# Token-major projections of a two-layer trunk: plain f32 products become three products of split halves, with the splits of h and of the first weight units moved ahead

## The chip, the cores and the metric

The kernel runs on one core of a Trainium2 chip. TensorE (PE) multiplies, VectorE (DVE) and ScalarE (ACT) do elementwise work, GpSimd (POOL) a little of it, and the sync engine (SP) issues the loads. PE's work shows in two rows of a profile: PE for the matmuls, PEld for the weight loads that go beside them. The metric is the device time of one launch in microseconds (us), lower is better.

## The reference, cut to what matters

Two layers run over 256 tokens (128 context, 128 latent) of width 1024. In each layer the normalised and modulated input `h` goes through one combined projection, four head groups read its columns, an output projection follows, and then a mixture of 32 experts, whose weights are the bulk of all bytes.

```python
hm = rms_norm(x, p['norm_mix_w']) * (1.0 + sc_m) + sh_m
# token_mixer(hm, p, cache):
split_at = [int(i) for i in np.cumsum(IN_SIZES)[:-1]]
a_qkv, a_z, a_dec, a_beta, r_qkv, r_g, n_qkv, s_bcx = jnp.split(h @ p['w_in'], split_at, axis=-1)
...
rq, rk, rv = [heads(a) for a in jnp.split(r_qkv, 3, axis=-1)]
nq, nk, nv = [heads(a) for a in jnp.split(n_qkv, 3, axis=-1)]
...
out = mixed @ p['w_out']
```

528 of the columns of `w_in` are wanted with tokens on the partitions: the 16 rates (`a_dec`, `a_beta`) and the values of retention and of neighbourhood attention (`rv`, `nv`, 256 each). They are the token-major projection. All others are made feature-major, in 12 units of 256 columns.

## The kernel before, in words

Five engines run their own instruction lists, and semaphores order them. Weights come through a ring of four slots (`ring`, also addressed as `ring_r` in the rounded type fp32r) in the order of the table `LOADS`: in layer 0 three `ADA` pieces, then `TOKW` (the 528 columns), then four `FEAT` pieces (three units each), and so on; in layer 1 `TOKW` goes to slot 0 and `FEAT` follows. The expert weights reuse the ring after the output projection has let go of it.

At the start of a layer ACT squares `x`, PE sums the squares (`norm_sum`) and fills time with `keep_busy`, ACT makes `rstd`, DVE scales, and `modulate(1)` finishes `h` in `hT`: ACT the first four 128-row tiles (`h_act`), DVE the last four (`h_dve`). Then, before the change:

- PE waits for all of `h` and makes the token-major projection in plain f32: for each half of the tokens 8 products of 512 columns (into banks 2 and 3), then 16 products of 16 columns for the rates (bank 4). A plain f32 product shows as two records in the trace.
- The feature-major units use a split: `high` is a value rounded to fp32r, `low` the rest, and a product is high·high + low·high + high·low, three fp32r products in place of one f32 product. ACT rounds `h` in one instruction (`ph_hi`) and the weights of a unit (`unit_high`, into `pw_hi`, two buffers), DVE subtracts (`h_lo`; `unit_low`, which writes the low half over the weights in the ring).
- DVE copies the token-major results out of PSUM first and makes the inputs of the gates, and only after that `h_lo` and the first `unit_low`.

PE's first unit waits for `h_lo` and for its `unit_low`. From then on each unit is 48 products, and ACT's copy of a finished unit out of PSUM marks its end. `free_of` says which drain frees a bank for a later unit. POOL clears `vp` (padded values) and the edges of `ub` at the start of a layer.

Of the kernel before, what the change touches and what calls it, by code (L numbers as in the profile page):

```python
# [28 lines left out]
P = 128  # L29
# [96 lines left out]
TOKCOLS = 16 + 2 * HEADS * HD  # L126
OUT_TILES = (4, 2, 2)
# [3 lines left out]
def layout(*parts):  # L131
# [30 lines left out]
    proj_mm=15, proj_act=10, proj_dve=5, conv_dve=1, silu_act=1, sc_dve=1,  # L162
    sp_in=1, sp_act=1, gates_dve=1,
    qk_sq=1, qk_mm=1, qk_rs=1, qk_dve=1, pad_act=1, pad_pool=1, gpad_act=1, gpad_pool=1, rope_mm=1, rope_dve=1, rpad_act=1, rpad_pool=1,
    p_hi=12, p_lo=12, zeroed=2, param_dma=16, param_big=16, x_new=4,
# [8 lines left out]
    h_hi=1, h_lo=1, route_oh=1, ht_mm=4, ht_act=4, rank_mm=1, flag=1, sel=4, selw=4,  # L174
# [5 lines left out]
def build_trunk(nc, src, dst):  # L180
    with ExitStack() as ctx:
# [115 lines left out]
        h_lo = hT_r[:]  # L297

# [53 lines left out]

        block = ctx.enter_context(nc.Block())
# [20 lines left out]
        def _(sp):  # L374
# [13 lines left out]
            def consumed(what, w, part):  # L388

                if what == ADA:  # L390
                    sp.wait_ge(sem["ada_mm"], ADA_TURN[w, part])
                elif what == TOKW:
                    sp.wait_ge(sem["proj_mm"], rise(w, "proj_mm", 3))
                elif what == FEAT:
                    sp.wait_ge(sem["proj_mm"], rise(w, "proj_mm", 3 * part + 6))
                else:
                    sp.wait_ge(sem["out_mm"], rise(w, "out_mm", part + 1))
# [58 lines left out]
        def _(pe):  # L456
# [9 lines left out]
            for l in range(DEPTH):  # L466
# [70 lines left out]
                for s in range(NS):  # L537
                    for k in range(KT):
                        last = mm(ps[:, proj_bank(2), 16 * s:16 * s + 16], hT[:, k, s * P:(s + 1) * P],
                                  slot[:, k * TOKCOLS:k * TOKCOLS + 16], start=k == 0, stop=k == KT - 1)  # L540
                last.then_inc(sem["proj_mm"], 1)

                free_of = {8: ("proj_dve", 1), 9: ("proj_dve", 2), 10: ("proj_dve", 3), 11: ("proj_act", 1),
                           12: ("proj_act", 2), 13: ("proj_act", 3), 14: ("proj_act", 4)}
                pe.wait_ge(sem["h_lo"], rise(l, "h_lo", 1))
                for v in range(12):
                    u = v + 3
# [16 lines left out]
                pe.wait_ge(sem["proj_dve"], rise(l, "proj_dve", 5))  # L564
# [418 lines left out]
        def _(act):  # L983
# [14 lines left out]
            for l in range(DEPTH):  # L998
                links = Links()

                logs_and_exps()
                for i in range(NORM_PARTS):
                    two = slice(2 * i, 2 * i + 2)
                    if l > 0:
                        act.wait_ge(sem["x_new"], rise(l - 1, "x_new", i + 1))
                    go(hT[:, two, :], xT[:, two, :], ACT.Square).then_inc(sem["norm_sq"], 1)
# [35 lines left out]
                inverse_rms(1)  # L1042
                if l == 0:
# [3 lines left out]
                act.wait_ge(sem["h_dve"], rise(l, "h_dve", 1))  # L1047
                act.wait_ge(sem["h_act"], rise(l, "h_act", 1))
                go(ph_hi, hT[:], ACT.Copy).then_inc(sem["h_hi"], 1)

                def unit_high(v):

                    i, cols = unit_slot(v)
                    slot = load_slot(FEAT, l, i - 1)
                    if v % 3 == 0:
                        act.wait_ge(slot_in[slot], load_landed(FEAT, l, i - 1))
                    if v > 1:
                        act.wait_ge(sem["proj_mm"], rise(l, "proj_mm", v + 2))
                    go(pw_hi[v % 2], tiles768(ring[slot][:], cols), ACT.Copy).then_inc(sem["p_hi"], 1)  # L1059

                def copy_unit(u, out, how=ACT.Copy):
# [15 lines left out]
                for v in range(3):  # L1077
                    act.wait_ge(sem["proj_mm"], rise(l, "proj_mm", v + 4))
                    go(raw[:, 2 * v:2 * v + 2, :, 1:129].rearrange("p m s t -> p (m s) t"),
                       bank(proj_bank(v + 3)).rearrange("p (m t) -> p m t", m=4), ACT.Copy).then_inc(sem["proj_act"], 1)  # L1080
                    unit_high(v + 2)
                copy_unit(6, A("natqk")[:, 0:512])
                unit_high(5)
                copy_unit(7, A("natqk")[:, 512:1024])
                unit_high(6)
                silus()
                copy_unit(8, zr, ACT.Silu)
                unit_high(7)
                copy_unit(9, A("retqk")[:, 0:512])
                unit_high(8)  # L1090
                copy_unit(10, A("retqk")[:, 512:1024])
                unit_high(9)
                copy_unit(11, zg, ACT.Silu)
# [5 lines left out]
                copy_unit(13, A("sx"))  # L1099
# [10 lines left out]
                act.wait_ge(sem["zeroed"], rise(l, "zeroed", 2))  # L1110
# [39 lines left out]
                act.wait_ge(sem["proj_mm"], rise(l, "proj_mm", 15))  # L1150
# [85 lines left out]
        def _(dve):  # L1236
# [4 lines left out]
            for l in range(DEPTH):  # L1241
# [14 lines left out]

                def modulate(n):
# [21 lines left out]
                modulate(1)  # L1279

                dve.wait_ge(sem["zeroed"], rise(l, "zeroed", 1))
                for s in range(NS):
                    dve.wait_ge(sem["proj_mm"], rise(l, "proj_mm", 1 + s))
                    v_in = bank(proj_bank(s)).rearrange("p (a i d) -> p a i d", i=2, d=HD)
                    v_out = vp[:, s].rearrange("p r j n -> p (r j) n")
                    copy(v_out[:, :, 0:HD], v_in[:, :, 0, :])
                    copy(v_out[:, :, P + HD:256], v_in[:, :, 1, :]).then_inc(sem["proj_dve"], 1)
                dve.wait_ge(sem["proj_mm"], rise(l, "proj_mm", 3))
                copy(gin, ps[:, proj_bank(2), 0:32].rearrange("p (s n) -> p s n", s=2)).then_inc(sem["proj_dve"], 1)
                dve.wait_ge(sem["proj_dve"], rise(l, "proj_dve", 3))  # L1290
                tt(spx[:, 0:16].rearrange("p (s n) -> p s n", s=2), gin[:, :, 0:8], bc(Q("dt_bias").unsqueeze(1), 2, 8), ALU.add)
                gam = param[:, PARAM["gamma_cols"].start:PARAM["gamma_rows"].stop]
                ts(spx[:, 16:28], gam, -1.0, None, ALU.mult).then_inc(chain_dve, 1)
                dve.wait_ge(chain_dve, links.next())
                stt(spa, spx, -1.0, spx, ALU.mult, ALU.max).then_inc(sem["sp_in"], 1)


                dve.wait_ge(sem["h_hi"], rise(l, "h_hi", 1))
                tt(h_lo, hT[:], ph_hi, ALU.subtract).then_inc(sem["h_lo"], 1)

                def unit_low(v):
# [5 lines left out]
                       ALU.subtract).then_inc(sem["p_lo"], 1)  # L1307

# [9 lines left out]
                for v in range(4):  # L1318
# [30 lines left out]
                dve.wait_ge(sem["proj_mm"], rise(l, "proj_mm", 13))  # L1349
                copy(A("sb"), bank(proj_bank(12))).then_inc(sem["proj_dve"], 1)  # L1350
                dve.wait_ge(sem["silu_act"], rise(l, "silu_act", 1))
                dve.wait_ge(sem["proj_mm"], rise(l, "proj_mm", 14))
# [3 lines left out]
                dve.wait_ge(sem["proj_mm"], rise(l, "proj_mm", 15))  # L1356
                dve.wait_ge(sem["proj_act"], rise(l, "proj_act", 10))
                tt(ub[:, :, :, 1:129].rearrange("p m s t -> p (m s) t"), bank(proj_bank(14)).rearrange("p (m t) -> p m t", m=4),
                   sxT.rearrange("p m s t -> p (m s) t"), ALU.mult).then_inc(sem["proj_dve"], 1)
                dve.wait_ge(sem["proj_dve"], rise(l, "proj_dve", 5))  # L1360
# [6 lines left out]
                dve.wait_ge(sem["zeroed"], rise(l, "zeroed", 2))  # L1367
# [307 lines left out]
        def _(pool):  # L1675
# [4 lines left out]
            for l in range(DEPTH):  # L1680
# [7 lines left out]
                G.memset(A("vp"), 0.0)  # L1688
                G.memset(ub[:, :, :, 0:130:129].rearrange("p m s t -> p (m s) t"), 0.0).then_inc(sem["zeroed"], 1)
# [3 lines left out]
                pool.wait_ge(sem["proj_mm"], rise(l, "proj_mm", 15))  # L1693
# [222 lines left out]
```

## Time and profile before

| | before |
|---|---|
| time, median of 3 runs | 1082.71 us (1080.81 to 1082.8) |
| the profiled execution, its own time | 1081.88 us |
| its span | 1079.8 us |
| PE busy | 898.5 us (83%) |
| DVE, ACT, POOL busy | 338.7, 217.0, 105.1 us |
| mean granted clock of PE | 0.935 |

The span is the time from the first to the last instruction of the profiled execution; its own time is 2.08 us longer. Busy PE time is the sum of modelled matmul durations that overlap, so the pace of matmuls is read from their starts, not from their durations.

### The profile page before, as it was taken

The numbers are of one execution on the slowest core, as the hardware profiler recorded it, in microseconds if no ns is written. First come the engines' busy times: TensorE is split into PE (matmuls) and PEld (weight loads), VectorE is DVE, ScalarE is ACT, GpSimd is POOL, SyncE is SP. The second block draws the span as 40 slices with busy tenths as digits, with TensorE's granted clock in tenths as the row PEclk, the third lists the DMA queues.
The fourth block names the chain that finished last, engine by engine and source line by source line (L and its number), as shares of the span: only waits on it lengthen the run. The fifth ranks groups of instructions, "written<-read, shape, count | busy, mean of one in ns | idle before, by whom it ended". The sixth has DMA issues, their size and how long they took to land.

```text
span 1079.8 us, 20471 instructions
## 1 busy us (share of the span) xinstructions
PE 898.5 (83%) x9320; PEld 677.1 (63%) x9320; DVE 338.7 (31%) x665; ACT 217.0 (20%) x382; POOL 105.1 (10%) x109
## 2 busy tenths in 40 slices
PE   4889998989999677767698999999999987766875
PEld 3479976878866444443446997677877744444542
DVE  0146465555142000000033647465613400000002
ACT  2324351212121000000040453321202200000000
POOL 0000021523001000000000002052500100000000
PEclk9889999999989988888998999999999888889888
DMA  9965386220387999999994356000409499999996
GB/s 381 425 261 213 139 344 256 81 78 9 128 344 308 421 421 422 421 422 420 418 432 188 118 234 244 5 2 7 158 1 404 173 422 421 421 420 422 421 421 254
DMA packets 33239, 299.05 MB, mean 277 GB/s; under 512 B 1792, under 2 KB 2048, under 8 KB 4992
## 3 DMA queue, kind: packets, MB, share of 16 engines
q1 hardware_dynamic: 32736, 296.67, 66.9%
q8 instruction: 75, 1.23, 0.5%
q0 software_dynamic: 416, 1.05, 0.3%
q14 instruction: 12, 0.10, 0.0%
HBM read 295.61 MB, written 2.10 MB: 276 GB/s over the span
## 4 chain that ended last, share of the span: by engine, by line
PE 55%; DMA 33%; DVE 7%; ACT 3%; issue 1%; POOL 0%; SPq 0%; DVEq 0%; POOLq 0%; ACTq 0%
DMA ring_all<-in_moe 31%; PE ps L879 8%; PE ps L814 5%; PE ps L558 4%; PE ps L560 4%; PE ps L559 4%; PE ps L668 4%; PE ps L480 3%; PE ps L534 3%; DMA ring<-in_ada_w 3%; PE ps L764 2%; PE ps L506 2%; PE ps L733 1%; PE ps L857 1%; PE ps L789 1%
## 5 line engine op out<-in xcount | busy, mean ns | idle before, releaser
L879 PE MATMUL ps<-ring_all,arena 128*32 128x256 f32 x2048 | 151.4, 462 | 98.6 <-DMA ring_all<-in_moe 97.4
L879 PEld LDWEIGHTS ps<-ring_all,arena 128*32 128x32 f32 x2048 | 82.1, 132 | 166.2 <-DMA ring_all<-in_moe 84.6
L558 PE MATMUL ps<-arena_r 128*128 128x256 f32 x384 | 109.9, 286 | 10.6 <-DVE ring_r L1306 10.6
L560 PE MATMUL ps<-arena_r,ring_r 128*128 128x256 f32 x384 | 110.3, 287 | 0.0
L559 PE MATMUL ps<-hT_r,arena_r 128*128 128x256 f32 x384 | 108.4, 282 | 0.0
L1641 DVE TENSOR_TENSOR arena<-ps,arena 128x256 f32<-128x256 f32 x16 | 6.8, 425 | 297.2 <-ACT arena L1216 297.2
L558 PEld LDWEIGHTS ps<-arena_r 128*128 128x128 f32 x384 | 74.0, 193 | 10.7 <-issue 10.7
L559 PEld LDWEIGHTS ps<-hT_r,arena_r 128*128 128x128 f32 x384 | 73.9, 193 | 0.0
L560 PEld LDWEIGHTS ps<-arena_r,ring_r 128*128 128x128 f32 x384 | 73.7, 192 | 0.0
L1306 DVE TENSOR_TENSOR ring_r<-ring,arena_r 128x2048 fp32r<-128x2048 f32 x24 | 54.8, 2291 | 56.5 <-ACT arena_r L1059 56.3
L480 PE MATMUL ps<-ring,condp 128*32 128x128 f32 x1536 | 55.1, 295 | 19.0 <-DMA ring<-in_ada_w 17.6
L1216 ACT ACTIVATE arena<-ps 128x256 f32<-128x256 f32 x16 | 6.1, 384 | 304.1 <-PE ps L879 304.1
L893 PE MATMUL ps<-ring_all,arena 128*32 128x512 f32 x512 | 58.6, 595 | 9.3 <-DVE arena L1645 7.8
L1742 POOL TENSOR_TENSOR arena<-arena,const 128x512 f32<-128x512 f32 x56 | 60.0, 1092 | 61.7 <-PE ps L668 25.1
L857 PEld LDWEIGHTS ps<-arena 128*128 128x128 f32 x512 | 58.4, 192 | 7.4 <-issue 7.4
L668 PE MATMUL ps<-arena 128*64 128x64 f32 x1664 | 56.0, 224 | 6.9 <-POOL arena L1742 4.8
L857 PE MATMUL ps<-arena 128*128 128x128 f32 x512 | 61.4, 278 | 0.1
L506 PE MATMUL ps<-const 128*128 128x512 f32 (+1 forms) x132 | 61.0, 594 | 0.0
L480 PEld LDWEIGHTS ps<-ring,condp 128*32 128x32 f32 x1536 | 44.6, 119 | 25.2 <-issue 17.5
L907 PE MATMUL ps<-arena 128*128 128x256 f32 x256 | 59.5, 386 | 0.0
L668 PEld LDWEIGHTS ps<-arena 128*64 128x64 f32 x1664 | 51.5, 138 | 12.7 <-POOL arena L1742 5.9
L907 PEld LDWEIGHTS ps<-arena 128*128 128x128 f32 x256 | 47.3, 190 | 19.2 <-ACT arena L1222 13.4
(276 smaller groups left out, 1102.5 us busy)
## 6 DMA issues: line engine op xcount, KB each, us to landing
ring_all<-in_moe SPq DMA_DIRECT2D x46, 4096.0 KB, 24.3
ring<-in_ada_w SPq DMA_DIRECT2D x16, 3072.0 KB, 11.0
ring<-in_w_feat SPq DMA_DIRECT2D x8, 3072.0 KB, 20.1
ring_all<-in_moe SPq DMA_DIRECT2D x4, 2048.0 KB, 22.3
ring<-in_w_tok SPq DMA_DIRECT2D x2, 2112.0 KB, 26.9
ring<-in_w_out SPq DMA_DIRECT2D x2, 2048.0 KB, 8.5
ring<-in_w_out SPq DMA_DIRECT2D x4, 1024.0 KB, 8.7
param<-in_param SPq DMA_DIRECT2D x2, 1280.0 KB, 17.2
```

The costliest lines, as they stand in the source:

```text
L480: last = mm(ps[j:j + 32, bank_in, column:column + P], condp[:, k, lead:lead + 32], slot[:, k * 768 + m * P:k * 768 + (m + 1) * P], start=u ...
L506: mm(ps[:, bank_out, cols], ident, const[:, cols], start=cols.start == 0, stop=True, skip_group_check=True)
L558: mm(out, hi, ph_hi[:, k, :], start=k == 0, stop=False)
L559: mm(out, hi, h_lo[:, k, :], start=False, stop=False)
L560: last = mm(out, low[:, k, tile], ph_hi[:, k, :], start=False, stop=k == KT - 1)
L668: last = mm(ps[part, out, h * P + HD * c:h * P + HD * (c + 1)], left[:, h, part], right[:, h, part], start=True, stop=True, tile_position= ...
L857: last = mm(ps[:, 5 + half, k * P:(k + 1) * P], ht[:, s, at:at + P], sel_cols[:, s, q * P:(q + 1) * P], start=s == 0, stop=s == 1)
L879: last = mm(ps[rows, 4, w * FF:(w + 1) * FF], xg[:, q % 2, k, rows], gate_rows(w, e, k), start=k == 0, stop=k == KT - 1, tile_position=(0, ...
L893: last = mm(ps[rows, 5 + half, :], act_t[:, kk * P + CAP * e:kk * P + CAP * (e + 1)], down_rows(kk, e, half), start=kk == 0, stop=kk == 1, ...
L907: last = mm(ps[:, f // 2, (f % 2) * TOK:(f % 2 + 1) * TOK], ysb[:, f * P:(f + 1) * P], sel_t[:, q % 2, :], start=q == 0 and f % 2 == 0, st ...
L1306: tt(tiles768(ring_r[slot][:], cols), tiles768(ring[slot][:], cols), pw_hi[v % 2], ALU.subtract).then_inc(sem["p_lo"], 1)
L1742: G.tensor_tensor(group(g, 6), group(g, 2), bc(levels[:, g, b, :].unsqueeze(1), HEADS, P), ALU.mult)\
```

## The change

The token-major projection becomes a split product too. ACT and DVE round the 528 columns into `tok_hi` (8 row tiles of 528, in a stretch of the arena that the units fill later), ACT the row tiles 0 to 3 in two instructions (`tok_high`, counted by `t_hi`), DVE the tiles 4 to 7 in one (`t_hi_late`). DVE subtracts in two instructions (`t_lo`), over the weights in the ring. PE makes high·high, then high·low weights, then low·high, with the columns cut in two pieces: 272 (rates and retention values) and 256. That is 96 fp32r products for each layer, into four banks, in place of 16 f32 products of 512 and 16 of 16 columns. `h` is rounded in four instructions of two tiles each, its low half made in two. DVE makes `h_lo` and the first two `unit_low` ahead of the copies out of PSUM. In layer 1 ACT's first `tok_high` stands between the squares of `x`, its second behind `rstd`, and DVE's `tok_high` ahead of `modulate(1)`; in layer 0 all stand behind `modulate(1)`. POOL clears the edges of `ub` only after the token-major products, as `tok_hi` covers them until then; the waits of DVE on `zeroed` follow. Banks and semaphore counts move by one unit.

```diff
+TOK_UNITS = 4
+TOK_CUT = (slice(0, 16 + HEADS * HD), slice(16 + HEADS * HD, TOKCOLS))
...
-                pe.wait_ge(sem["h_act"], rise(l, "h_act", 1))
-                pe.wait_ge(sem["h_dve"], rise(l, "h_dve", 1))
-
-                slot = weights_here(TOKW, l, 0)
+                def tok_mm(s, cut, k, h, weights, start=False, stop=False):
+                    cols = TOK_CUT[cut]
+                    return mm(ps[:, proj_bank(2 * s + cut), 0:cols.stop - cols.start], h[:, k, s * P:(s + 1) * P], weights[:, k, cols],
+                              start=start, stop=stop)
+
+                tok_lo = tok_rows(l, ring_r)
+                for k in range(KT):
+                    if k % 2 == 0:
+                        pe.wait_ge(sem["h_hi"], rise(l, "h_hi", k // 2 + 1))
+                        if k < 4:
+                            pe.wait_ge(sem["t_hi"], rise(l, "t_hi", k // 2 + 1))
+                        else:
+                            pe.wait_ge(sem["t_hi_late"], rise(l, "t_hi_late", 1))
+                    for s in range(NS):
+                        for cut in range(2):
+                            tok_mm(s, cut, k, ph_hi, tok_hi, start=k == 0)
+                for k in range(KT):
+                    if k % 4 == 0:
+                        pe.wait_ge(sem["t_lo"], rise(l, "t_lo", k // 4 + 1))
+                    for s in range(NS):
+                        for cut in range(2):
+                            tok_mm(s, cut, k, ph_hi, tok_lo)
+                pe.wait_ge(sem["h_lo"], rise(l, "h_lo", 2))
                 for s in range(NS):
-                    for k in range(KT):
-                        last = mm(bank(proj_bank(s)), hT[:, k, s * P:(s + 1) * P],
-                                  slot[:, k * TOKCOLS + 16:(k + 1) * TOKCOLS], start=k == 0, stop=k == KT - 1)
-                    last.then_inc(sem["proj_mm"], 1)
...
+                    for cut in range(2):
+                        for k in range(KT):
+                            last = tok_mm(s, cut, k, h_lo, tok_hi, stop=k == KT - 1)
+                        last.then_inc(sem["proj_mm"], 1)
...
+                def tok_high(part):
+
+                    two = slice(2 * part, 2 * part + 2)
+                    act.wait_ge(slot_in[load_slot(TOKW, l, 0)], load_landed(TOKW, l, 0))
+                    go(tok_hi[:, two, :], tok_rows(l, ring)[:, two, :], ACT.Copy).then_inc(sem["t_hi"], 1)
...
-                go(ph_hi, hT[:], ACT.Copy).then_inc(sem["h_hi"], 1)
+                for i in range(4):
+                    two = slice(2 * i, 2 * i + 2)
+                    if i == 2:
+                        act.wait_ge(sem["h_dve"], rise(l, "h_dve", 1))
+                    go(ph_hi[:, two, :], hT[:, two, :], ACT.Copy).then_inc(sem["h_hi"], 1)
```

How this moves instructions shows best in the lists of DVE and ACT. First DVE's list of layer 0, from the last instruction of `modulate(1)` to the first `unit_low`, before the change (`arena<-ps` are the values copied to `vp`, `state` and `comb` the gates' inputs, `hT_r` is the low half of h, `ring_r` a low half of weights):

```order
L1276 TENSOR_SCALAR hT<-hT,scale,adaT 128x128 [waits h_scaled,mod_scale]
L1286 COPY arena<-ps 128x4x64 [waits proj_mm,zeroed]
L1287 COPY arena<-ps 128x4x64
L1286 COPY arena<-ps 128x4x64 [waits proj_mm]
...
L1289 COPY state<-ps 128x32 [waits proj_mm]
L1291 TENSOR_TENSOR state<-state,param 128x16 [waits proj_dve]
...
L1295 SCALAR_TENSOR_TENSOR comb<-state 128x28 [waits chain_dve]
L1299 TENSOR_TENSOR hT_r<-hT,arena_r 128x2048 [waits h_hi]
L1306 TENSOR_TENSOR ring_r<-ring,arena_r 128x8x256 [waits p_hi] x4
```

And the same stretch in the change:

```order
L1317 TENSOR_SCALAR hT<-hT,scale,adaT 128x128 [waits h_scaled,mod_scale]
L1296 CAST arena_r<-ring 128x2112 [waits slot_in3]
L1340 TENSOR_TENSOR ring_r<-ring,arena_r 128x2112 [waits t_hi]
L1340 TENSOR_TENSOR ring_r<-ring,arena_r 128x2112 [waits t_hi_late]
L1344 TENSOR_TENSOR hT_r<-hT,arena_r 128x1024 [waits h_hi] x2
L1325 TENSOR_TENSOR ring_r<-ring,arena_r 128x8x256 [waits p_hi] x2
L1354 COPY state<-ps 128x16 [waits proj_mm,zeroed]
L1357 COPY arena<-ps 128x2x64
```

The low half of h and the first two units no longer stand behind copies that wait for the end of the token-major products (`proj_mm`); three instructions on the token-major weights stand ahead of them. In layer 1 the ACT list changes ahead of `rstd` as well; this is it in the change, from the squares of x (`hT<-xT`) to the first weight units (`arena_r<-ring 128x2048`):

```order
L1033 ACTIVATE hT<-xT 128x512 [waits x_new] x2
L1024 ACTIVATE arena_r<-ring 128x1056 [waits slot_in0]
L1033 ACTIVATE hT<-xT 128x512 [waits x_new] x2
L1046 ACTIVATE rstd<-ps 128x256 [waits norm_mm]
L1048 ACTIVATE rstd<-rstd 128x256 [waits chain_act]
L1024 ACTIVATE arena_r<-ring 128x1056 [waits slot_in0]
L1058 ACTIVATE hT<-hT,adaT,scale 128x128 [waits mod_scale,h_scaled]
...
L1084 ACTIVATE arena_r<-hT 128x512 [waits h_act]
...
L1084 ACTIVATE arena_r<-hT 128x512 [waits h_dve]
...
L1094 ACTIVATE arena_r<-ring 128x2048 [waits slot_in1]
```

Before, none of the two `arena_r<-ring 128x1056` was there, and one `arena_r<-hT 128x2048` that waited for both halves of `h` stood in the place of the four of 512.

## Rows read from the trace of the kernel before

**Rows 1.** The page's part 4: shares of the chain that ended last.

```profile
PE 55%; DMA 33%; DVE 7%; ACT 3%; issue 1%; POOL 0%; SPq 0%; DVEq 0%; POOLq 0%; ACTq 0%
```

**Rows 2.** That chain in layer 0: start us, us, what.

```profile
40.39 15.70 PE ps L534 x32
56.09 3.49 PE ps L539 x32
...
64.86 0.55 PE ps L558
65.42 0.21 PE ps L559
```

**Rows 3.** The same chain in layer 1.

```profile
558.86 3.19 ACT hT L1031 x8
...
562.33 13.97 PE ps L534 x32
576.30 3.49 PE ps L539 x32
...
585.07 0.55 PE ps L558
```

**Rows 4.** PE's timeline, both layers: start, us, engine line op.

```profile
36.49 1.96 PE L506 MATMUL ps<-const 128*128 128x512 f32 x4
...
70.28 0.28 PE L558 MATMUL ps<-arena_r 128*128 128x256 f32 x1
...
72.05 0.28 PE L558 MATMUL ps<-arena_r 128*128 128x256 f32 x1
...
556.54 5.31 PE L506 MATMUL ps<-const 128*128 128x512 f32 x12
```

**Rows 5.** Stretches: length, busy time (count) by engine, PEclk, DMA share, GB/s.

```profile
40.00:44.00 4.00, 3.61 (x5) 1.65 (x6) 0.00 (x0) 2.65 (x3) 0.00 (x0) 0.60 1.05 449
64.00:68.00 4.00, 3.14 (x15) 3.17 (x16) 2.92 (x2) 0.00 (x0) 0.00 (x0) 0.50 0.96 412
562.00:564.00 2.00, 1.68 (x4) 0.87 (x5) 0.23 (x1) 1.79 (x2) 0.00 (x0) 1.00 1.00 430
585.00:590.00 5.00, 4.93 (x23) 4.96 (x24) 2.13 (x1) 0.00 (x0) 0.00 (x0) 0.50 0.74 318
```

**Rows 6.** ACT's timeline: the first unit's rounding, and the first copies of finished units.

```profile
43.59 3.71 ACT L1059 ACTIVATE arena_r<-ring 128x2048 fp32r<-128x2048 f32 x2 [1.25 <-DMA ring<-in_w_feat]
...
72.31 0.60 ACT L1079 ACTIVATE arena<-ps 128x512 f32<-128x512 f32 x1 [10.99 <-PE ps L560]
...
593.43 0.60 ACT L1079 ACTIVATE arena<-ps 128x512 f32<-128x512 f32 x1 [11.91 <-PE ps L560]
```

**Rows 7.** Groups by line and form: busy us, mean ns of one, idle before.

```profile
L1006 ACT ACTIVATE hT<-xT 128x512 f32<-128x512 f32 x8 | 4.7, 624 | 2.5 <-DVE xT L1539 2.5
L1013 ACT ACTIVATE arena<-xT 128x1024 f32<-128x1024 f32 x2 | 2.1, 1057 | 35.9 <-DVE xT L1539 35.9
L1306 DVE TENSOR_TENSOR ring_r<-ring,arena_r 128x2048 fp32r<-128x2048 f32 x9 | 20.6, 2293 | 24.9 <-ACT arena_r L1059 24.8
L1453 DVE COPY arena<-gdec 128x512 f32<-128x512 f32 x2 | 0.9, 427 | 0.2
L1315 DVE TENSOR_SCALAR arena<-arena,param 128x256 f32<-128x256 f32 x12 | 3.3, 349 | 3.1 <-ACT arena L1079 3.1
L1315 DVE TENSOR_SCALAR hT<-arena,param 128x256 f32<-128x256 f32 x4 | 7.2, 1836 | 0.1
```

**Rows 8.** The load of TOKW in layer 1: its issue, and us from issue to landing.

```profile
530.88 2.59 SPq L386 DMA_DIRECT2D ring<-in_w_tok  x1
...
ring<-in_w_tok SPq DMA_DIRECT2D x1, 2112.0 KB, 21.6
```

**Rows 9.** Timelines in layer 1: DVE ahead of `modulate(1)`, POOL clearing `vp`.

```profile
550.63 4.22 DVE L1539 SCALAR_TENSOR_TENSOR xT<-ps,adaT,xT 128x128 f32<-128x128 f32 x16
557.60 2.36 DVE L1262 TENSOR_TENSOR hT<-xT,rstd 128x1024 f32<-128x1024 f32 x2 [2.75 <-ACT rstd L1021]
...
555.17 1.80 POOL L1688 MEMSET arena<- 128x2048 f32 x1
```

**Rows 10.** SP's own waits: line, waited for, us in total, times, longest.

```profile
SPq L397 <- PE ps L814: 123.1, 6, 47.4
```

**Rows 11.** Weight loads beside the units' products, 70 to 124 us, by form.

```profile
L558 PEld LDWEIGHTS ps<-arena_r 128*128 128x128 f32 x154 | 28.9, 188 | 0.0
```

More of the change, by code:

```diff
@@ L297, in build_trunk @@
         h_lo = hT_r[:]
+        tok_hi = arena_r[:, ARENA["vtok"].start:ARENA["vtok"].start + KT * TOKCOLS].rearrange("p (k n) -> p k n", k=KT)
         ph_hi, pw_hi = (arena_r[:, ARENA["gpad"]].rearrange("p (k t) -> p k t", k=KT),
@@ L351, in proj_bank, with tok_rows @@
             return (u + 2) % 8
+        def tok_rows(l, kind):
+            return kind[load_slot(TOKW, l, 0)][:, 0:KT * TOKCOLS].rearrange("p (k n) -> p k n", k=KT)
         block = ctx.enter_context(nc.Block())
@@ L537, in _ @@
[L537 to L544, printed above, removed]
@@ L1003, in _ @@
                     two = slice(2 * i, 2 * i + 2)
+                    if l > 0 and i == 2:
+                        tok_high(0)
                     if l > 0:
@@ L1042, in _ @@
                 inverse_rms(1)
+                if l > 0:
+                    tok_high(1)
                 if l == 0:
@@ L1057, in unit_high, with copy_unit @@
                     if v > 1:
-                        act.wait_ge(sem["proj_mm"], rise(l, "proj_mm", v + 2))
+                        act.wait_ge(sem["proj_mm"], rise(l, "proj_mm", TOK_UNITS + v - 1))
                     go(pw_hi[v % 2], tiles768(ring[slot][:], cols), ACT.Copy).then_inc(sem["p_hi"], 1)
-                def copy_unit(u, out, how=ACT.Copy):
+                def copy_unit(v, out, how=ACT.Copy):
+                    u = TOK_UNITS + v
                     act.wait_ge(sem["proj_mm"], rise(l, "proj_mm", u + 1))
@@ L1255, in norm_scale, with tok_high @@
                     return stt(scale1[:], adaT[:, at:at + KT, :], 1.0, bc(Q(name).unsqueeze(2), KT, NS), ALU.add, ALU.mult)
+                def tok_high():
+                    dve.wait_ge(slot_in[load_slot(TOKW, l, 0)], load_landed(TOKW, l, 0))
+                    copy(tok_hi[:, 4:8, :], tok_rows(l, ring)[:, 4:8, :]).then_inc(sem["t_hi_late"], 1)
                 def modulate(n):
@@ L1277, in modulate @@
                     last.then_inc(sem["h_dve"], 1)
[L1279 to L1299, printed above, removed]
                 def unit_low(v):
@@ L1307, in unit_low @@
                        ALU.subtract).then_inc(sem["p_lo"], 1)
+                if l > 0:
+                    tok_high()
+                modulate(1)
+                if l == 0:
+                    tok_high()
+                for half in range(2):
+                    four = slice(4 * half, 4 * half + 4)
+                    if half == 0:
+                        dve.wait_ge(sem["t_hi"], rise(l, "t_hi", 2))
+                    else:
+                        dve.wait_ge(sem["t_hi_late"], rise(l, "t_hi_late", 1))
+                    tt(tok_rows(l, ring_r)[:, four, :], tok_rows(l, ring)[:, four, :], tok_hi[:, four, :], ALU.subtract).then_inc(sem["t_lo"], 1)
+                for half in range(2):
+                    four = slice(4 * half, 4 * half + 4)
+                    dve.wait_ge(sem["h_hi"], rise(l, "h_hi", 2 * half + 2))
+                    tt(h_lo[:, four, :], hT[:, four, :], ph_hi[:, four, :], ALU.subtract).then_inc(sem["h_lo"], 1)
+                for v in range(2):
+                    unit_low(v)
+                dve.wait_ge(sem["zeroed"], rise(l, "zeroed", 1))
+                for s in range(NS):
+                    for cut in range(2):
+                        u = 2 * s + cut
+                        dve.wait_ge(sem["proj_mm"], rise(l, "proj_mm", u + 1))
+                        if cut == 0:
+                            copy(gin[:, s, :], ps[:, proj_bank(u), 0:16])
+                        at = 16 if cut == 0 else 0
+                        v_in = ps[:, proj_bank(u), at:at + HEADS * HD].rearrange("p (j i d) -> p j i d", i=2, d=HD)
+                        copy(vp[:, s, cut, :, 0:HD], v_in[:, :, 0, :])
+                        copy(vp[:, s, cut, :, P + HD:256], v_in[:, :, 1, :]).then_inc(sem["proj_dve"], 1)
+                dve.wait_ge(sem["proj_dve"], rise(l, "proj_dve", TOK_UNITS))
+                tt(spx[:, 0:16].rearrange("p (s n) -> p s n", s=2), gin[:, :, 0:8], bc(Q("dt_bias").unsqueeze(1), 2, 8), ALU.add)
+                gam = param[:, PARAM["gamma_cols"].start:PARAM["gamma_rows"].stop]
+                ts(spx[:, 16:28], gam, -1.0, None, ALU.mult).then_inc(chain_dve, 1)
+                dve.wait_ge(chain_dve, links.next())
+                stt(spa, spx, -1.0, spx, ALU.mult, ALU.max).then_inc(sem["sp_in"], 1)
                 def conv_tap(tap, out, inp, taps, tiles):
@@ L1316, in conv_tap @@
                     return last
-                for v in range(4):
+                for v in range(2, 4):
                     unit_low(v)
@@ L1348, in _ @@
                     unit_low(v)
-                dve.wait_ge(sem["proj_mm"], rise(l, "proj_mm", 13))
-                copy(A("sb"), bank(proj_bank(12))).then_inc(sem["proj_dve"], 1)
+                dve.wait_ge(sem["proj_mm"], rise(l, "proj_mm", TOK_UNITS + 10))
+                copy(A("sb"), bank(proj_bank(TOK_UNITS + 9))).then_inc(sem["proj_dve"], 1)
                 dve.wait_ge(sem["silu_act"], rise(l, "silu_act", 1))
-                dve.wait_ge(sem["proj_mm"], rise(l, "proj_mm", 14))
+                dve.wait_ge(sem["proj_mm"], rise(l, "proj_mm", TOK_UNITS + 11))
                 tt(norm[:, 0:1024], A("qkv")[:, 0:1024], A("qkv")[:, 0:1024], ALU.mult)
```

60 lines of the change are left out of this document (33 added, 27 removed).

## The prediction, made before the change was run

> **What bounds the kernel now.** I read the chain that ended last first: PE has 55% of it, DMA 33%, DVE 7% [rows 1]. Then that chain in order of time at the start of both layers, since only this stretch is edited. In layer 0, PE goes from the token-major products (15.70 us) to the products for the rates (3.49 us) and stands still from 59.58 to the first unit at 64.86 [rows 2]; in layer 1 it is 13.97 and 3.49 us and a gap from 579.79 to 585.07 [rows 3]. The gap is DVE's: gate inputs, `h_lo`, the first `unit_low`. So PE is the bound here, then DVE for 5.28 us in each layer, and no load is on the path.
>
> Last come the clock and the pace. After the gap the granted clock is 0.50 [rows 5], the lower of the two levels, and a unit's product starts every 0.21 us [rows 2]; later 15 products take 72.05 - 70.28 us, 0.118 us each [rows 4]. ACT's first copy of a finished unit, at 72.31 and 593.43 [rows 6], marks the end of all that the change touches. Behind it everything waits for PE in the same order as before, and the expert loads wait for the output projection (L814) [rows 10], so an earlier mark should move the rest as a whole. I therefore work out where these two marks fall.
>
> **What the products cost.** Out go 32 f32 records of 512 columns and 32 of 16: 19.19 us in layer 0, 17.46 us in layer 1, where the clock is high throughout [rows 2, 3, 5]. In come 96 fp32r products, half of 272 and half of 256 columns. The nearest row is the unit's product of 256 columns at 0.118 us [rows 4]; by columns 272 cost 0.125, the mean is 0.1217, and 96 of them 11.7 us. Below, the pace might not change with 16 columns: 11.3 us. Above, no row shows an fp32r product wider than 256 columns; if the 272 were worked off like plain f32 (13.97 / 16 = 0.873 us for 512 columns, 0.464 for 272), the sum is 48 x 0.464 + 48 x 0.118 = 27.9 us. Types, operands and the 128-column loads are those of the units, so I take 11.7 and keep the upper end as a rival.
>
> **Layer 0.** `modulate(1)` on ACT ends just ahead of 40.39, and TOKW was there by then, as PE began without a DMA wait [rows 2]. ACT now does two `tok_high` of 1056 columns; the nearest row is 1057 ns for 1024 columns [rows 7], so about 1.0 us each back to back, to 42.5. Four roundings of h follow; the 512-column row is 624 ns [rows 7], the steps between them some 0.5. The first ends at 43.1, and PE starts at 43.15, which is 2.76 us later than before: the cost of splitting. PE has then stood still since its filler ended at 38.45 [rows 4]. Before, the clock was already down for most of the 4 us from 40 (0.60) after a shorter gap [rows 5], so I count on the lower level at the start. How long: with 15 products of 0.21 us after the gap in layer 0, about 3.1 us (64.86 to 68.0); in layer 1 the stretch is full of the lower clock from 585 to 590 [rows 5], about 5.3 us; before it some 2.9 us from 40.39. The mean is 3.8. In it a product takes 0.22 instead of 0.122, a loss of 1.7 us (1.3 to 2.4). Token-major products end at 43.15 + 11.7 + 1.7 = 56.55.
>
> Does DVE keep up? It rounds its four tiles right behind `modulate(1)` (from 39.2, done by 41.6 at the slowest), subtracts from 42.5 on: 2112 columns at 2293 ns for 2048 [rows 7] are 2.36, two of them reach 47.2; `h_lo` in two halves of about 1.2 reaches 49.6; two `unit_low` of 2.2 reach 54.0. PE needs them at about 48.9, 52.8 and 56.55. Each is there, with 1.7 us to spare or more. ACT's `unit_high` comes at 44.5, behind FEAT's landing (43.59, [rows 6]). So the gap of 5.28 us goes away, and with it the slow stretch behind it, which cost 15 x (0.21 - 0.118) = 1.4. Unit 0 is 48 x 0.118 = 5.66, the copy starts 0.4 later: 62.6 in place of 72.31, **9.7 us**.
>
> The copies that moved behind the two `unit_low` hold nothing up: they must free bank 2 for the fifth unit, 22 us on, and the third `unit_low` waits for ACT, which waits for unit 0, as before. If that cover were gone, their 3 us would stand between units 1 and 2.
>
> **Layer 1.** The first `tok_high` needs TOKW: 530.88 + 21.6 = 552.5 [rows 8]. ACT comes to it after the second square, at about 553.4, 0.9 us later, and x for the third square is ready at 553.8, for the fourth at 554.85 [rows 9]: one more microsecond of ACT work fits, and the last square starts where it did. The second `tok_high` fits between `rstd`, which DVE uses from 557.60 on, and the scaled h at 558.86 [rows 3, 9]. DVE's `tok_high` has from 554.85 to 557.60 [rows 9]. Its price is open: a copy of 512 columns between SBUF tiles takes 427 ns [rows 7], from which 2112 columns are about 1.3 us; at the subtraction's rate it is 2.4. Both fit.
>
> One row speaks against it. DVE's tensor_scalar of 256 columns takes 349 ns, but 1836 on average in the place where POOL clears memory at the same time [rows 7], and POOL clears `vp` from 555.17 to 556.97 [rows 9]. By that, a rounding that loses to POOL would start at 556.97 and end at 558.3, and `rstd` would be used 0.7 us late. I take nothing, as DVE's last update of x ends at 554.85 and the rounding is next in its list, and keep 0.7 for the range. The Trainium skill (SBUF — State Buffer, Who interferes with whom) says that a cast can take a port pair that VectorE shares with GpSimd, and that whoever issues first holds it for the whole instruction while the other fully blocks: by it the sum would be 0 or 0.7 us more, as DVE or POOL is first.
>
> PE's filler ends at 561.85 [rows 4]; h is done by ACT at 562.05 [rows 3], the first rounding 0.65 later, so PE starts at 562.85 in place of 562.33. After a gap of 0.48 the clock stayed high [rows 5]; I take the same for 1.0. Products to 574.55, unit 0 and its copy at 580.6, where DVE's last low half is needed at 574.55 and due at 571.4. Against 593.43 that is **12.8 us**: the products 5.8, the gap 5.28, its slow stretch 24 x 0.092 = 2.2 (23 starts lie between 585 and 590, [rows 5]), less the 0.5 of the later start.
>
> **Sum.** 9.7 + 12.8 = 22.5 us. The profiled execution took 1081.88 us, 0.8 less than the median of the runs, so 1081.88 - 22.5 = 1059.4 for a profile and some 1060 for a median. Everything else adds nothing: POOL's later clearing of `ub` has 60 us before its reader, and the next load into TOKW's slot is read by the tenth unit.
>
> **Rivals.** (1) The clock. If PE's gap of 1.0 us in layer 1 lets it fall, a slow stretch of 5.3 us costs 2.4, and one as long in layer 0 0.7 more: 1063. For it: gaps of 1.9 and 5.28 us were followed by slow stretches; against it: 0.48 was not. (2) Layer 1's ACT waits for TOKW. It has 0.9 us in hand; each further microsecond of the load delays `rstd` by one. With 3 us, 1062. Against it: the load lies right behind the expert weights that set PE's own time there. (3) The gain is real here and is given back before the output projection, by a load that keeps its old time: 1082. Against it: behind the first unit no row of the chain here waits for a load. (4) The other side: a 272-column fp32r product costs what plain f32 does, 0.339 us more than I count, 96 times over both layers: 32.5 us, 1092. From 0.236 us more a product the change loses. Nothing here shows such a width; that the pace of 256 is almost bare columns speaks against it. (5) The weight loads don't hide. Each product now loads its own 128 columns, where one load served 512 columns before. If a load of 188 ns [rows 11] were added to each of 192 products the kernel would be at 1095. The units do the same loads at 0.118 us a product [rows 4], so it is unlikely. The Trainium skill (TensorE: Matmul & The Clock Gate, What overlaps and what doesn't) says that loads overlap running matmuls only when the row group differs, which would be this case; the trace disagrees, since 0.118 us is less than the load alone.
>
> **Chances.** My forecast 0.76 (own range 1056.5 to 1062.5, by 11.3 for the products, slow stretches of 2.9 to 5.3 us and 0.7 for the port), rival 1 0.10, rival 2 0.05, rival 3 0.03, rivals 4 and 5 together 0.03; 0.03 for more gain than counted, such as a clock that stays high. The range runs from 1055 to 1064.5. About 0.2% (2 us) tells a change from none here: faster 0.94, same 0.03, slower 0.03.
>
> **What would show it.** Right: ACT's first copy near 62.6 and, counted from the last square of layer 1, 12.8 us earlier; no gap of PE between token-major products and units; starts 0.12 us apart; DVE's copies to `vp` behind the first two `unit_low`. Wrong: starts of 272-column products far over 0.13 us, PE waiting for `t_lo` or `h_lo`, `rstd` of layer 1 later against the fourth square, or units further apart than 5.66 us.

## The result, and the profile after

| | before | after |
|---|---|---|
| median of the runs | 1082.76 us (1080.81 to 1086.0, 4 runs) | 1065.62 us (1063.82 to 1069.65, 4 runs) |
| ratio | | 0.984 (0.981 to 0.987) |
| the profiled execution, its own time | 1081.88 us | 1066.11 us |
| its span | 1079.8 us | 1064.3 us |
| records on PE | 9320 | 9384 |
| mean granted clock of PE | 0.935 | 0.942 |

The change is worth 17.1 us, where 22.5 were forecast. I read the places that were edited first. PE's timeline of the changed kernel (start, us, engine, line, count, and in brackets the idle time before it) in layer 0 and in layer 1:

```profile
42.60 6.43 PE L536 MATMUL ps<-arena_r 128*128 128x272 f32 x32 [4.40 <-ACT arena_r L1084]
48.87 4.08 PE L536 MATMUL ps<-ring_r,arena_r 128*128 128x272 f32 x32
52.79 4.05 PE L536 MATMUL ps<-arena_r,hT_r 128*128 128x272 f32 x32
56.68 0.28 PE L577 MATMUL ps<-arena_r 128*128 128x256 f32 x1
...
559.86 4.17 PE L536 MATMUL ps<-arena_r 128*128 128x272 f32 x32 [0.91 <-ACT arena_r L1084]
563.86 4.08 PE L536 MATMUL ps<-ring_r,arena_r 128*128 128x272 f32 x32
567.78 4.05 PE L536 MATMUL ps<-arena_r,hT_r 128*128 128x272 f32 x32
571.67 0.28 PE L577 MATMUL ps<-arena_r 128*128 128x256 f32 x1
```

The units follow the token-major products with no gap. ACT's first copies of finished units:

```profile
62.59 0.60 ACT L1115 ACTIVATE arena<-ps 128x512 f32<-128x512 f32 x1 [3.70 <-PE ps L579]
...
577.59 0.60 ACT L1115 ACTIVATE arena<-ps 128x512 f32<-128x512 f32 x1 [3.70 <-PE ps L579]
```

In layer 0 this mark is 9.72 us earlier than in [rows 6]. In layer 1 the fourth square starts at 551.70 here and at 554.89 before, so the copy comes 25.9 us behind it in place of 38.5: 12.65 us gained. Together that is 22.37 us, but the span fell by 15.5 only. So about 7 us were lost again in stretches that the diff doesn't touch.

To find them I took the same instruction in both traces, one after the other, and subtracted the starts. The difference is 9.72 us until about 148 us of the changed kernel, 4.85 from 158 us on, and 3.3 from 194 us on, and then it stays. The first loss lies in one place. PE's timeline there (L486 are the products of three adaLN pieces that are multiplied in one go, `ADA_TOGETHER`; L512 is the filler):

```profile
141.71 7.84 PE L486 MATMUL ps<-ring,condp 128*32 128x128 f32 x278
152.34 0.62 PE L486 MATMUL ps<-ring,condp 128*32 128x128 f32 x10 [2.79 <-issue]
152.89 3.22 PE L512 MATMUL ps<-const 128*128 128x512 f32 x4
155.90 1.98 PE L634 MATMUL ps<-const,arena 128*128 128x128 f32 x12
```

The same rows of the kernel before:

```profile
151.43 8.07 PE L480 MATMUL ps<-ring,condp 128*32 128x128 f32 x288
159.43 1.98 PE L506 MATMUL ps<-const 128*128 128x512 f32 x4
161.25 1.47 PE L615 MATMUL ps<-const,arena 128*128 128x128 f32 x12
...
164.27 1.16 PE L631 MATMUL ps<-arena 128*128 128x128 f32 x8 [0.97 <-ACT arena L1148]
```

PE now stands still for 2.79 us behind the 278th of 288 products, in the middle of the third piece, where its list has no wait on a semaphore ("issue"). Windows of the changed kernel around it (length, busy time and count of PE, PEld, DVE, ACT, POOL, then PEclk, DMA share, GB/s):

```profile
142.68:149.96 7.28, 6.87 (x250) 6.60 (x242) 2.35 (x7) 5.53 (x27) 0.00 (x0) 1.00 0.66 240
149.96:152.34 2.38, 0.00 (x1) 0.00 (x1) 2.35 (x5) 0.00 (x0) 0.00 (x0) 1.00 1.07 451
152.34:155.00 2.66, 2.66 (x13) 1.24 (x14) 1.25 (x2) 0.49 (x1) 0.00 (x0) 0.72 0.99 425
155.00:160.00 5.00, 4.03 (x25) 3.27 (x24) 2.02 (x6) 1.45 (x1) 0.00 (x0) 0.81 0.99 426
```

Two things show. While PE stands, the DMA engines are full. And behind the stop the granted clock is at the lower of its two levels for a part of both windows (their means are 0.72 and 0.81), so the four fillers take 3.22 us in place of 1.98. Stop and clock together are the 4.87 us.

The DMA queues (packets, MB, share of 16 engines) in two windows, 143.8 to 149.9 and 149.9 to 152.4 us:

```profile
q1 hardware_dynamic: 64, 1.57, 70.5%
q0 software_dynamic: 9, 0.02, 1.0%
...
q1 hardware_dynamic: 46, 1.13, 106.1%
q8 instruction: 1, 0.02, 2.3%
```

Queue q8 is named "instruction". Over the whole run it has 76 packets with 1.25 MB, 16.4 KB each, and PE has 18,768 records (products and weight loads): about 250 for each packet. A packet of q8 starts at 142.68, none follows while PE works on 492 records (250 and 242 in the first window above), and the next one starts at 149.96, takes 0.94 us, and PE goes on 1.44 us after its end. The kernel before has such a pause too (465 records from 153.12 to 160.02 us) and doesn't stop, so the pause alone is not the cause. From this comes the theory that the runs had to test.

### The profile page after: what moved, and what is told of

Its sections match the earlier page's. It is cut to its first block, busy times and chain, and to the rows that moved or that the text cites. A ratio compares the mean times of both kernels' runs of the same rounds, so it can differ in the third digit from the quotient of the medians.

```text
span 1064.3 us, 20633 instructions
## 1 busy us (share of the span) xinstructions
PE 886.5 (83%) x9384; PEld 680.6 (64%) x9384; DVE 350.9 (33%) x683; ACT 220.8 (21%) x392; POOL 106.0 (10%) x109
## 3 DMA queue, kind: packets, MB, share of 16 engines
q8 instruction: 76, 1.25, 0.5%
## 4 chain that ended last, share of the span: by engine, by line
PE 54%; DMA 34%; DVE 6%; ACT 3%; issue 2%; POOL 0%; SPq 0%; DVEq 0%; POOLq 0%; ACTq 0%
DMA ring_all<-in_moe 32%; PE ps L898 8%; PE ps L833 5%; PE ps L579 4%; PE ps L577 4%; PE ps L578 4%; PE ps L687 4%; PE ps L486 3%; DMA ring<-in_ada_w 3%; PE ps L536 2%; PE ps L783 2%; PE ps L512 2%; PE ps L876 1%; PE ps L752 1%; PE ps L912 1%
## 5 line engine op out<-in xcount | busy, mean ns | idle before, releaser
L486 PE MATMUL ps<-ring,condp 128*32 128x128 f32 x1536 | 56.0, 297 | 21.1 <-DMA ring<-in_ada_w 17.0
L687 PE MATMUL ps<-arena 128*64 128x64 f32 x1664 | 56.4, 224 | 8.1 <-POOL arena L1804 4.8
L486 PEld LDWEIGHTS ps<-ring,condp 128*32 128x32 f32 x1536 | 45.4, 119 | 27.4 <-issue 20.7
L512 PE MATMUL ps<-const 128*128 128x512 f32 (+1 forms) x132 | 61.5, 598 | 0.0
L687 PEld LDWEIGHTS ps<-arena 128*64 128x64 f32 x1664 | 51.6, 138 | 14.2 <-POOL arena L1804 5.9
```

Of the source, the lines that this page charges most:

```text
L486: last = mm(ps[j:j + 32, bank_in, column:column + P], condp[:, k, lead:lead + 32], slot[:, k * 768 + m * P:k * 768 + (m + 1) * P], start=u ...
L512: mm(ps[:, bank_out, cols], ident, const[:, cols], start=cols.start == 0, stop=True, skip_group_check=True)
L687: last = mm(ps[part, out, h * P + HD * c:h * P + HD * (c + 1)], left[:, h, part], right[:, h, part], start=True, stop=True, tile_position= ...
```

## The experiments

**Theory 1**: PE runs out of instructions. Its list comes in blocks through the same DMA engines as the weights, one block came late, and the change moved the border ahead of that block into the joined adaLN stretch: each layer has 64 PE records more (96 products and 96 weight loads in place of 64 and 64) and three waits more, 67 instructions ahead of the stretch. **Theory 2**: the stretch meets the loads at another time, since all is 9.7 us earlier, and the list has no part in it. **Theory 3**: only the clock's phase differs. The first two runs move the list alone, the third is the control for the added instructions, and the fourth leaves the list and moves the loads.

**A shift of the changed kernel by 189.** Two fulfilled waits make one instruction here (the page counts 20,822 instructions, 189 more than the changed kernel's 20,633, for the 378 waits):

```diff
             pe.wait_ge(cond_e, 1)
+            for _ in range(378):
+                pe.wait_ge(cond_e, 1)
```

> The changed kernel with 189 instructions more at the start of PE's list (waits on a semaphore that has already been reached, where PE is idle for its first weights), so that with the 67 that the change added ahead of the adaLN stretch the list is shifted by one whole block of 256. Theory 1 (PE runs out of instructions inside the stretch because the next block of 256 comes late through busy DMA engines, and the 67 moved a block's border into the stretch): the stop of 2.79 us behind 278 products goes away, the clock stays at 1.00 up to 160 us, and the time falls by about 4.9 us to some 1060.7. Theory 2 (the stop comes from when the stretch runs against the loads, whatever its place in the list): the stop stays, 1065.6. Theory 3 (only the phase of the clock): the stop stays and times scatter as before, 1064 to 1070.

Measured: 1061.73 us (ratio 0.9815, 0.9797 to 0.9833). The stretch is whole again:

```profile
144.97 8.07 PE L488 MATMUL ps<-ring,condp 128*32 128x128 f32 x288
152.97 1.98 PE L514 MATMUL ps<-const 128*128 128x512 f32 x4
```

The added waits delayed the first copy of a unit by 3.26 us, to 65.85. From that copy to layer 1's fourth square it takes 482.79 us, against 489.10 in the changed kernel and 482.58 before: all 6.3 us are back, the second loss too. The total is 3.9 us less, as the added waits cost a part.

**The kernel before, shifted by 67.** The same two lines with `range(134)`.

> The kernel before with 67 instructions more at the start of PE's list, nothing else. Theory 1: the adaLN stretch of the old kernel now holds the block's border where the changed one has it, PE stops some 10 products ahead of the stretch's end for 1 to 3 us, and the time rises by 2 to 5 us, to 1085 to 1088. Theories 2 and 3: no stop, 1082.8 as before.

Measured: 1086.23 us, in place of 1082.42 in the same comparison (ratio 1.0035, 1.0022 to 1.0048). Nothing that computes was edited, and the old kernel got the new one's stop, at the same product:

```profile
151.63 7.84 PE L482 MATMUL ps<-ring,condp 128*32 128x128 f32 x278
162.39 0.62 PE L482 MATMUL ps<-ring,condp 128*32 128x128 f32 x10 [2.92 <-issue]
162.95 1.98 PE L508 MATMUL ps<-const 128*128 128x512 f32 x4
```

Its clock stayed up (1.98 us for the four fillers), so this stop cost 3.3 us only. The first copy of a unit comes at 72.52 here and at 72.31 before, so the loads met the stretch at nearly the same time as before. Theories 2 and 3 expected no stop, and both fall as an account of it.

**The changed kernel, shifted by 256** (`range(512)`).

> The changed kernel with 256 instructions more at the start of PE's list: the same place of the borders as in the changed kernel, but more instructions than in the run with 189. Theory 1: the stop of about 2.8 us stays at the same product, 1065.6. If the added instructions help in some other way, by delaying PE at the start for example, this one should be as fast as the run with 189 (1060.7).

Measured: 1076.37 us. The stop stands at the same product:

```profile
151.58 8.00 PE L488 MATMUL ps<-ring,condp 128*32 128x128 f32 x278
162.35 0.62 PE L488 MATMUL ps<-ring,condp 128*32 128x128 f32 x10 [2.77 <-issue]
```

The time is not the one expected: PE got through the added waits only at 30.68 us and the first copy came 9.88 us later than in the changed kernel. I had taken PE to be idle there for as long as they take; at about 0.11 us each they outlast its wait for the first weights. As a control for the stop the run holds, as a time it says nothing.

The three traces also tell where in the list the stop stands. Ahead of it PE has 3009 records (products, weight loads and waits) in the changed kernel, 3009 in the old one shifted by 67, and 3265 here, which is 256 more; and q8 has 77 packets here, one more than in the changed kernel. So a block is 256 instructions, and as the joined stretch has 576 records (288 products, 288 loads), every version has two borders or more in it. PE stops at the third, near the end of the stretch, and runs over the others. In the kernel before, record 3010 is the first one behind PE's wait for ACT, which ends at 164.27, and the packet ahead of it had ended at 160.90: there the border costs nothing.

**The list as changed, later loads.**

```diff
                     if holds[slot] is not None:
                         consumed(*holds[slot])
+                        if l == 0 and (what, part) == (ADA, 5):
+                            consumed(ADA, 1, 2)
```

> The changed kernel with its instructions where they are; only the loads of the adaLN pieces 5 to 7 of layer 0 are issued when the last of the three joined pieces has been multiplied, so that less goes through the DMA engines while PE works on the joined stretch. Theory 1: the block of instructions comes in time, no stop, about 4.9 us less, some 1060.7; the three pieces are multiplied from about 178 us on, so that a delay of their loads by some 10 us may eat up a part. Theory 2 (timing against the loads) expects the same of this run. Theory 3: the stop is not the cause, no change, 1065.6.

Measured: 1058.14 us (ratio 0.9789, 0.9766 to 0.9812). With the same list, PE doesn't stop, and the DMA engines are nearly idle in the stretch. Its timeline and windows:

```profile
140.41 8.07 PE L488 MATMUL ps<-ring,condp 128*32 128x128 f32 x288
148.40 1.99 PE L514 MATMUL ps<-const 128*128 128x512 f32 x4
```

```profile
141.50:145.25 3.75, 3.75 (x147) 3.75 (x143) 0.97 (x3) 3.35 (x17) 0.00 (x0) 1.00 0.09 32
145.25:148.70 3.45, 3.45 (x121) 3.25 (x111) 1.29 (x4) 2.16 (x13) 0.00 (x0) 1.00 0.03 5
```

The windows run from one packet of q8 to the next: 290 and 232 records, not 492. From first copy to fourth square it takes 482.60 us, and the postponed loads held nothing up. So it needs both, that border in the stretch and full DMA engines. Not all of the 7.5 us is the stop's, though: in the profile the first copy already comes 1.30 us earlier than in the changed kernel (61.29), as 96 adaLN products ahead of the edit took 2.83 us in place of 4.38, at a higher clock.

**DVE's order alone**, in the kernel before (the lines leave their places further down):

```diff
                 modulate(1)
+                for v in range(2):
+                    unit_low(v)
+                dve.wait_ge(sem["proj_mm"], rise(l, "proj_mm", 3))
+                dve.wait_ge(sem["h_hi"], rise(l, "h_hi", 1))
+                tt(h_lo, hT[:], ph_hi, ALU.subtract).then_inc(sem["h_lo"], 1)
                 dve.wait_ge(sem["zeroed"], rise(l, "zeroed", 1))
```

> The kernel before, its f32 token-major products unchanged, with DVE's order alone changed: the first two unit_low stand ahead of everything that waits for the token-major products, then h_lo, then the copies of the retention and rate values. The low half of h must stay behind the f32 products, since it overwrites the h that they read. PE's gap of 5.28 us in each layer should shrink to h_lo alone, 2.3 us for 2048 columns, so 5.8 to 6 us less in both layers; with the clock still falling in such a gap some 1076.6, with the clock staying high up to 3.6 us less, 1073. If the gap was not DVE's own work, no change, 1082.4.

Measured: 1078.56 us (ratio 0.9961, 0.9941 to 0.9982), 4.4 less than the 1082.96 beside it, where 5.8 to 6 or more were expected. PE's gap is `h_lo` as expected, and it is enough to bring the clock down (the window's PEclk is the 0.50 in the second fence):

```profile
61.61 0.58 PE L558 MATMUL ps<-arena_r 128*128 128x256 f32 x1 [2.38 <-DVE hT_r L1293]
...
581.79 0.58 PE L558 MATMUL ps<-arena_r 128*128 128x256 f32 x1 [2.39 <-DVE hT_r L1293]
```

```profile
62.00:67.00 5.00, 5.00 (x25) 5.00 (x25) 1.43 (x7) 0.88 (x4) 0.00 (x0) 0.50 0.97 418
```

In layer 1 the copy comes 35.4 us behind the fourth square: the order alone is worth 3.2 of the 12.65 us there. The other 9.5 came only with the split; with f32 products `h_lo` can't be made before they end, as it overwrites the `h` that they read.

**The split with the old order of the units**, in the kernel with later loads; the two `unit_low` stand behind the copies to `vp` again:

```diff
-                for v in range(2):
-                    unit_low(v)
...
-                for v in range(2, 4):
+                for v in range(4):
                     unit_low(v)
```

> The changed kernel with the later loads of the earlier run (1058.1), and one part of the change undone: the first two unit_low stand behind the copies of the token-major values again. DVE's last small operation there ends about 1.1 us behind the last product, two unit_low of 2.25 us follow, and the first unit needs the first of them: a gap of 3.4 us in each layer, and a slow stretch of the clock behind it of 1.4 to 2.2 us; together 9 to 11 us more, about 1068. If PE had to wait for nothing there (the split alone being the gain), 1058.

Measured: 1068.47 us, 10.3 more than the kernel that it starts from. The gap is there in both layers:

```profile
60.26 0.38 PE L579 MATMUL ps<-arena_r 128*128 128x256 f32 x1 [3.29 <-DVE ring_r L1327]
...
575.36 0.39 PE L579 MATMUL ps<-arena_r 128*128 128x256 f32 x1 [3.30 <-DVE ring_r L1327]
```

In layer 1 the copy comes 3.56 us later against the fourth square, the gap and hardly more, so the clock's part of the expectation didn't come true there. In layer 0 the first products behind the gap still ran at the higher level, and a slow stretch followed some 1.3 us later (PEclk 1.00 from 60.2 to 61.5 us, 0.51 from 61.5 to 65).

**The clock held in layer 0**, also on later loads: `keep_busy(7, 2)` becomes `keep_busy(7, 6)`.

> The changed kernel with the later loads (1058.1), and four more filler products of 512 columns on PE in layer 0, in the 4.4 us in which PE waits for the first rounded values. If the slow start of layer 0's token-major products (6.66 us for the first 32 in place of 4.18 in layer 1) comes from the clock, which stands at 0.50 there after the wait, the first 32 take 4.2 us and the time falls by 2.4, to some 1055.7. If the products of layer 0 are slow for another reason (the loads that run beside them), no change, 1058.1.

Measured: 1060.27 us (1057.76 to 1063.97), not less than 1058.14. Locally it did what was expected:

```profile
36.89 5.40 PE L514 MATMUL ps<-const 128*128 128x512 f32 x12
43.25 4.18 PE L538 MATMUL ps<-arena_r 128*128 128x272 f32 x32 [0.97 <-ACT arena_r L1086]
```

The first 32 products take 4.18 us in place of the 6.66 with later loads alone, so it was the clock. But the expected 1055.7 didn't come. The profiled run is the slowest of the five, and its clock was down in other places than in the run that it starts from. Ahead of the edit 96 adaLN products took 4.90 us in place of 2.83, so the first copy came only 0.30 us earlier. Behind it the run lost 1.66 us between 165 and 175 us, 1.65 between 215 and 220 (PEclk 0.84, 0.82 and 0.66), and over 2 us more between 690 and 700 in layer 1 (PEclk 0.56 and 0.76, against 1.00).

**Both layers' lists.** The run before, and ahead of each of the last seven expert groups of layer 0:

```diff
+                        if l == 0 and q > 0:
+                            for _ in range(50):
+                                pe.wait_ge(cond_e, 1)
                         gate_up(q)
```

> The run before (later loads, four more fillers) with 25 waits more, already fulfilled, ahead of each of the last seven groups of experts in layer 0, where PE idles 4 to 6 us for their weights: 175 instructions that move the blocks of PE's list in layer 1 alone to where they lay in the run with 189. Theory 1: the stop of 1.15 to 1.25 us without any wait that stands in layer 1 of the changed kernel near its output weights' load goes away, 1.2 to 1.6 us less, about 1054.3. If that stop is not one of instructions, it stays: 1055.7; if the added waits delay the experts, more.

Measured: 1057.9 us (1056.83 to 1060.47; ratio 0.9772, 0.9736 to 0.9808), the fastest of all, though not apart from 1058.14. The changed kernel has a second stop without a wait in layer 1, as the load of the output weights ends (DMA share 0.81 from 755 to 758 us); the changed kernel, and this one at the same place:

```profile
755.82 2.29 PE L687 MATMUL ps<-arena 128*64 128x64 f32 x71 [0.28 <-DVE arena L1565]
759.36 0.86 PE L687 MATMUL ps<-arena 128*64 128x64 f32 x22 [1.25 <-issue]
```

```profile
752.18 2.84 PE L689 MATMUL ps<-arena 128*64 128x64 f32 x90 [0.36 <-issue]
```

The stop shrank (1.38 us in the run with the clock held) but didn't vanish.

All profiles side by side, read off the timelines: the joined stretch from first to last product, the way from layer 0's first copy to layer 1's fourth square, from that square to layer 1's first copy, and the longest stop without a wait in layer 1's L687 or its equivalent ("-" where it is under 0.7 us; the kernels shifted by 189 and by 67 and the last one have one of 0.36 to 0.43):

| kernel | joined stretch | copy to square | square to copy | stop in layer 1 |
|---|---|---|---|---|
| before | 8.07 | 482.58 | 38.54 | - |
| after | 11.25 | 489.10 | 25.90 | 1.25 |
| after, shifted by 189 | 8.07 | 482.79 | 25.92 | - |
| before, shifted by 67 | 11.39 | 485.80 | 38.69 | - |
| after, shifted by 256 | 11.39 | 492.32 | 25.90 | 1.42 |
| later loads | 8.06 | 482.60 | 25.89 | 1.15 |
| order alone | 8.07 | 484.18 | 35.38 | - |
| units behind | 8.07 | 484.12 | 29.45 | 1.15 |
| clock held | 8.06 | 484.55 | 25.91 | 1.38 |
| both lists | 8.07 | 484.02 | 25.91 | - |

The last column has a stop of over 1 us in just those kernels that have the changed kernel's borders in layer 1, give or take 16 instructions; the layer 0 stop stands in just the three with that border near the end of the stretch and loads beside it.

## Why the prediction was right here and wrong there

- **The products**: 96 in 11.8 us in layer 1 (559.86 to 571.67), 11.7 forecast. So 272 columns cost what columns make them cost, and the 96 weight loads hide; rivals 4 and 5 fall.
- **Layer 0**: 9.72 us, 9.7 forecast. PE starts 0.55 us early (42.60, 43.15 forecast), 0.25 us of it because the fillers ahead of the edit already start at 36.24 in place of 36.49, and the slow stretch costs 2.3 us (14.08 us for all products, less 11.8) where 1.7 were taken. The two misses cancel, so the agreement to 0.02 us is luck. The clock falls here because PE stands for 4.40 us; the held clock showed that.
- **Layer 1**: 12.65 us, 12.8 forecast. The gap of 0.91 us left the clock up, so rival 1 falls here; what it said of layer 0 nearly came (2.4 us, 2.3 measured). TOKW was there in time; rival 2 falls. DVE's rounding takes 1.25 us (1.3 by the nearest copy), and DVE was first at the port:

```profile
551.58 1.25 DVE L1296 CAST arena_r<-ring 128x2112 fp32r<-128x2112 f32 x1
```

```profile
551.80 1.11 POOL L1745 TENSOR_TENSOR arena<-const 128x24 f32<-128x24 f32 x1 [225.73 <-DVE xT L1598]
552.85 1.80 POOL L1747 MEMSET arena<- 128x2048 f32 x1
```

  POOL's small operation takes 1.11 us, against 0.23 in the kernel before without the rounding beside it; it ends 0.08 us behind the rounding, and nothing waits for it. That agrees with the rule that the prediction cited (the Trainium skill, SBUF — State Buffer, Who interferes with whom): the one that came first kept the port, and 0 was the right one of the two sums.
- **The sum** of the local terms was right: 22.37 us against 22.5.
- **The step that failed** is "an earlier mark should move the rest as a whole", and with it "Everything else adds nothing". I counted the added PE instructions by the time that they take, and not as places in PE's list. 67 more of them put a block's border 10 products ahead of the end of the joined stretch, where the next loads fill the DMA engines: 4.87 us in layer 0, and a stop of 1.25 us in layer 1. Rival 3 came nearest, a loss ahead of the output projection, but it named a load of data, and the change to the data loads' times was not the cause: the old kernel stops too once its list is shifted. After the first copy of layer 1 the rest took 0.4 us longer than before, less than the stop alone. So the two marks fell where they were forecast, and the median of 1065.62 us, above the range's end of 1064.5, comes from what lies between and behind them.
- **What stays open** is the loss of 1.54 us between 185 and 194 us. The clock is down there, behind gaps of 0.71 and 1.09 us that every profile here has (a window of the changed kernel; PEclk is the 0.76):

```profile
185.00:190.00 5.00, 3.83 (x49) 3.21 (x50) 0.74 (x2) 1.19 (x2) 4.25 (x5) 0.76 0.95 357
```

  Before, with the shift by 189 and with later loads the clock stays at 1.00 behind them. Dips of about 1.6 us stand at this or another place in seven of the ten profiles, the fastest version's too. Runs of one kernel spread over several us, and such dips may be why, which one profile for each kernel can't show; what sets them off was not found, and whether the stop causes the one after it was not shown.

## What to carry to other kernels

An instruction has a place in a list as well as a duration. When a change adds instructions to the busiest engine, look for stretches of many short instructions beside full DMA engines, and afterwards look there for idle time that nothing released. Moving the list by some idle instructions tells in one run whether the list is to blame; moving the loads out of such a stretch looks like the better cure, as it held for a list that was 16 instructions longer too (the run with the clock held).

## What was not expected of the hardware

- PE's instructions come through the DMA engines, and a late block stops it: 2.77 to 2.92 us in layer 0 of three kernels, 1.15 to 1.42 in layer 1 of five. PE went on 1.4 us after the end of the packet in layer 0's cases (150.90 to 152.34 in the changed kernel). The Trainium skill (Runtime: NRT & Kernel Launch, Instruction fetch mechanics) says that an engine's instruction memory is refilled in 16 KiB blocks of 256 instructions by the sequencer's own DMA queue, and that crossing a border is mostly hidden. The packets' size agrees (16.4 KB); hidden it was not, where the DMA share stood at 1.07.
- A gap of 2.38 us brought the clock to 0.50 at once in layer 0 (order alone); behind one of 3.29 us (units behind) the first products still ran at the higher level and the slow stretch came some 1.3 us later; behind the 3.30 us in layer 1 none came. The length of a gap alone doesn't tell.
- A fulfilled pair of waits on PE costs about 0.11 us: with 256 pairs in a row in place of 189 the first product moved from 23.24 to 30.68 us.
